# Time mix scan: key products and side products moved into the two waits for the unknowns, dense products regrouped by twos

## The chip, the cores and the metric

One core of a Trainium2 chip (a trn2 part) runs the whole program. The core has a matrix engine (TensorE, PE in the profile; its weight loads are PEld), a vector engine (VectorE, DVE), a scalar engine (ScalarE, ACT), GpSimd (POOL) and SyncE (SP), which issues most DMA transfers. The metric is device time in microseconds (us), the median of several runs of one launch. Everything is computed in 32-bit floating point. A matrix product of this type appears in the trace as two passes, so a count of "x2" in a row of the trace is one product, while a count of "x2" in a list of the program's order is two products.

## The reference, cut to what matters

The program computes a block with an RWKV-7 time mix and a sliding window attention, each with a convolutional feed-forward part, and then a second block with three more kinds of attention. The change touches only the time mix. Its core is a recurrence over 512 tokens for 16 heads of 64 values:

```python
def step(S, inp):
    r_t, d_t, k_t, v_t, a_t, b_t = inp
    sa = jnp.einsum('bhij,bhj->bhi', S, a_t)
    S = (S * d_t[:, :, None, :] + sa[..., None] * b_t[:, :, None, :]
         + v_t[..., None] * k_t[:, :, None, :])
    return S, jnp.einsum('bhij,bhj->bhi', S, r_t)

_, y = lax.scan(step, state0, tuple(seq_first(z) for z in (r_h, decay, k_h, v_h, vec_a, vec_b)))
```

The inputs of the recurrence come from dense products of the token mixes with weights (`r = xr @ w_rkv[0]`, `k = xk @ w_rkv[1]`, `v = xv @ w_rkv[2]`, decay, gate), and the output goes through a norm per head, a gate and the product with `w_o`.

## The kernel before, in words

The 16 heads are handled as 8 pairs (PAIRS = 8); a pair fills the 128 partitions, one head in each half of 64. The 512 tokens are 8 chunks of 64 (NC = 8, CH = 64). For each pair `TimeMix` does, on the matrix engine and in this order: `opening_tensor` (products of keys and queries within chunks, transpositions), `levels_tensor` (the inverse of a triangular matrix in five levels), and `scan_tensor`, the part that the change touches. Within each engine the order is the order in which the code is written; engines are tied together by semaphores (`S.done(ins, name)` signals a step, `wait_ge` waits for it).

All products with 64 x 64 weights use a quarter of the 128 x 128 array each. `PLACES` pairs input rows of one head with output rows of the other (the two quarters off the diagonal), and `HEADS` keeps input and output in the same half (the two quarters on it). One loop over either issues two products, one in each of two quarters.

The scan of pair n does this:

- The last block of the levels, called the B5 block here (L654 and L708), ends with the first half of the unknowns: `unknowns_tensor` (L708) for chunks 0 to 3 into bank 0. ScalarE copies bank 0 to `xu` (L925, signal "xu0"), and VectorE copies the last level's result (L1122, signal Z5_1).
- Both are waited for before the second half of the unknowns (L708, chunks 4 to 7, bank 1) and `to_state` of chunks 0 to 3 (L722), which need them. ScalarE copies bank 1 (L925, "xu1").
- That is waited for before `to_state` of chunks 4 to 7 (L722, done "mr1"). The key products (L742, `kt` by `vt`, bank 2, done "keys") are interleaved with these.
- The products called first (L754, bank 2, done "first") add to the key products. The side products (L751, `vt` by `ga`, bank 7, done "side") are interleaved with them. Key products and side products depend on nothing that the scan computes.
- Then come the state's steps c = 1 to 7. Each waits for VectorE's scaled state (L1154), and issues the next state's products (L767), and products for the output y (L772, L775).

Between these blocks stand the fills. `fill(i)` issues one dense product of 128 x 128 weights by 128 x 512 for the next pair (`dense_tensor`, part 12 + i; L530 for r, L540 for v, L546 and L548 for the gate); in the last pair it is one product of the output projection instead (L801). There are 15 fills, i = 0 to 14, in each scan. Two of them carry small sums for the next pair's keys behind them: `key_sum_tensor` (L554) and `key_spread_tensor` (L562), whose results VectorE uses in its own small steps (`key_unit`, L1065, and `b`, L1068, among them), which stand between its scaled states by the table `in_scan`.

Of the kernel before, what the change touches and what calls it, by code (L numbers as in the profile page):

```python
# [31 lines left out]
NC = T // CH  # L32
# [105 lines left out]
class Steps:  # L138
# [9 lines left out]
    def at(self, turn, name):  # L148
        return turn * len(self.names) + (self.index[name] + 1)
# [85 lines left out]
def refined(dve, v, r, done):  # L235
# [36 lines left out]
LEVEL_DVE = (["bonus", "gram_b0", "gram_k0", "z_first", "x_first", "gram_b1", "gram_k1"]  # L272
             + [f"{w}{lv}_{g}" for lv in LEVELS[:-1] for g in range(2) for w in "ZX"]
             + [f"Z{LAST}_0", f"Z{LAST}_1"])
SCAN_PE = ["xu0", "xu1", "mr0", "keys", "mr1", "side", "first"] + [f"state{c}" for c in range(1, NC - 1)] + ["y"]
SCAN_ACT = ["xu0", "xu1"]
SCAN_DVE = ["lasts", "m0", "r0", "m1", "r1"] + [f"state{c}" for c in range(1, NC)]
TAIL_PE = ["var", "spread"]
# [11 lines left out]
class TimeMix:  # L290
# [7 lines left out]
    def __init__(self, k):  # L298
# [9 lines left out]
        self.level_dve = Steps(k.sem("mix_level_dve"), LEVEL_DVE)  # L308
        self.scan_pe = Steps(k.sem("mix_scan_pe"), SCAN_PE)
        self.scan_act = Steps(k.sem("mix_scan_act"), SCAN_ACT)  # L310
# [401 lines left out]
    def scan_tensor(self, pe, n, fill):  # L712

        ps, S, V, A, L = self.k.ps, self.scan_pe, self.scan_dve, self.scan_act, self.level_dve
        vt, kt, ga = self.by_chunk(self.t["VT"]), self.by_chunk(self.t["KTM"]), self.ga

        def to_state(c):  # L720
            for rows in self.HEADS:
                ins = pe.matmul(ps[rows, c // 4, c % 4 * P:c % 4 * P + P], self.xu[rows, c, 0:CH],  # L722
                                ga[rows, c, 1:3, :].rearrange("p w t -> p (w t)"), start=True, stop=True)
            return ins

        def at(c):
            return slice(c * CH, c * CH + CH)

        fill(0)
        pe.wait_ge(L.sem, L.at(n, f"Z{LAST}_1"))  # L730
        pe.wait_ge(A.sem, A.at(n, "xu0"))
        for i in range(4):
            found = self.unknowns_tensor(pe, 4 + i)
            ins = to_state(i)
        S.done(found, "xu1")
        S.done(ins, "mr0")
        fill(1)
        pe.wait_ge(A.sem, A.at(n, "xu1"))
        for i in range(4):
            for c in (2 * i, 2 * i + 1):  # L740
                for rows, other in self.PLACES:
                    found = pe.matmul(ps[rows, 2, at(c)], kt[other, c, :], vt[other, c, :], start=c == 0, stop=True,  # L742
                                      skip_group_check=c > 0)
            ins = to_state(4 + i)
        S.done(found, "keys")
        S.done(ins, "mr1")
        fill(2)
        pe.wait_ge(S.sem, S.at(n, "keys"))
        for c in range(NC):
            for rows, other in self.PLACES:  # L750
                side = pe.matmul(ps[rows, 7, at(c)], vt[other, c, :], ga[other, c, 4, :], start=c == 0, stop=True,  # L751
                                 skip_group_check=c > 0)
            for rows in self.HEADS:
                ins = pe.matmul(ps[rows, 2, at(c)], ga[rows, c, 1, :], self.xu[rows, c, CH:P], start=False, stop=True,  # L754
                                skip_group_check=True)
        S.done(side, "side")
        S.done(ins, "first")
        fill(3)
        i = 4
        for c in range(1, NC):  # L760
            state = self.s[c % 2]
            pe.wait_ge(V.sem, V.at(n, f"state{c}"))
            if c == 1:
                pe.wait_ge(S.sem, S.at(n, "side"))
            if c < NC - 1:
                for rows in self.HEADS:
                    ins = pe.matmul(ps[rows, 2, at(c)], self.mr[rows, c, 0:CH], state[rows], start=False, stop=True,  # L767
                                    skip_group_check=True)
                S.done(ins, f"state{c}")
            for b in (0, 1) if c == 1 else (c,):  # L770
                for rows in self.HEADS:
                    ins = pe.matmul(ps[rows, 7, at(b)], self.xu[rows, b, CH:P], ga[rows, b, 2, :], start=False, stop=True,  # L772
                                    skip_group_check=True)
            for rows in self.HEADS:
                ins = pe.matmul(ps[rows, 7, at(c)], state[rows], self.mr[rows, c, CH:P], start=False, stop=True,  # L775
                                skip_group_check=True)
            if c == NC - 1:
                S.done(ins, "y")
            for _ in range(1 if c in (1, 3, 7) else 2):
                fill(i)  # L780
                i += 1

# [22 lines left out]
    def tensor(self, pe):  # L805
        self.out_left = list(self.OUT)
        self.start_tensor(pe)
        self.dense_tensor(pe, 0, 0, 8)
        self.gate_tensor(pe)
        self.dense_tensor(pe, 0, 8, 10)  # L810
        self.fold_tensor(pe)
        self.dense_tensor(pe, 0, 10, 13)
        pe.wait_ge(self.masks_loaded, 16)
        self.key_sum_tensor(pe, 0)
        self.dense_tensor(pe, 0, 13, 25)
        self.key_spread_tensor(pe, 0)
        self.dense_tensor(pe, 0, 25, 27)
        in_level = [(1, 0), (1, 1), (2, 1), (3, 0), (3, 1), (4, 0), (4, 1), (5, 0)]
        for n in range(PAIRS):
            more = n + 1 < PAIRS  # L820

            def last_fill(count):
                if not more:
                    for _ in range(count):
                        self.out_tensor(pe)

            def level_fill(lv, half):
                if n and (lv, half) == (2, 0):
                    self.spread_tensor(pe, n - 1)
                if (lv, half) in in_level:  # L830
                    if more:
                        first = 4 + in_level.index((lv, half))
                        self.dense_tensor(pe, n + 1, first, first + 1)
                    last_fill(1)

            def scan_fill(i):
                if more:
                    self.dense_tensor(pe, n + 1, 12 + i, 13 + i)
                    if i == 1:
                        self.key_sum_tensor(pe, n + 1)  # L840
                    if i == 4:
                        self.key_spread_tensor(pe, n + 1)
                last_fill(1)

            self.opening_tensor(pe, n)
            if more:
                self.dense_tensor(pe, n + 1, 0, 1)
            if n:
                self.var_tensor(pe, n - 1)
            if more:  # L850
                self.dense_tensor(pe, n + 1, 1, 4)
            self.levels_tensor(pe, n, level_fill)
            self.scan_tensor(pe, n, scan_fill)
        self.out_tensor(pe)
        self.var_tensor(pe, PAIRS - 1)
        for _ in range(2):
            self.out_tensor(pe)
        self.spread_tensor(pe, PAIRS - 1)
        while self.out_left:
            self.out_tensor(pe)  # L860
# [3054 lines left out]
```

## Time and profile before

| | |
|---|---|
| time before, median of 3 runs | 2184.67 us (2182.64 to 2185.25) |
| span of the profiled execution, first to last instruction | 2180.1 us |
| PE busy, share of the span | 2153.8 us, 99% |
| DVE busy | 1180.4 us, 54% |
| ACT busy | 757.1 us, 35% |
| the eight scans lie between | about 97.8 and 477 us of the span |

The span is 4.6 us below the median of the runs; the profile gives no other time of its own. A busy PE in this table is an engine that has a pass in flight, and the ends of passes are modelled, so what a block of products costs is read from the start of one block to the start of the next. The trace gives starts in us from the span's first instruction. The scan of the second pair, which is used below, lies between 149 and 173 us.

### The profile page before, as it was taken

The numbers are of one execution on the slowest core, as the hardware profiler recorded it, in microseconds if no ns is written. First come the engines' busy times: TensorE is split into PE (matmuls) and PEld (weight loads), VectorE is DVE, ScalarE is ACT, GpSimd is POOL, SyncE is SP. The second block draws the span as 40 slices with busy tenths as digits, with TensorE's granted clock in tenths as the row PEclk, the third lists the DMA queues.
The fourth block names the chain that finished last, engine by engine and source line by source line (L and its number), as shares of the span: only waits on it lengthen the run. The fifth ranks groups of instructions, "written<-read, shape, count | busy, mean of one in ns | idle before, by whom it ended". The sixth has DMA issues, their size and how long they took to land.

```text
span 2180.1 us, 38309 instructions
## 1 busy us (share of the span) xinstructions
PE 2153.8 (99%) x15064; PEld 1527.7 (70%) x15064; DVE 1180.4 (54%) x2724; ACT 757.1 (35%) x1719; POOL 5.3 (0%) x13
## 2 busy tenths in 40 slices
PE   7999999999999999999999999999999999999999
PEld 3555555558688888875486888888868556584557
DVE  7455545534766653354347666632758667443554
ACT  2444444433233320145432333200322453224553
POOL 0000000000000000000000000000000000000000
PEclk9999999999999999999999999999999999999999
DMA  3111111022222231211112222322241111221112
GB/s 119 63 35 35 35 35 35 31 82 86 77 97 77 96 125 54 92 39 40 59 58 94 80 93 80 101 107 81 82 100 68 49 40 58 78 78 39 35 44 78
DMA packets 25811, 150.01 MB, mean 69 GB/s; under 512 B 2912, under 2 KB 3808, under 8 KB 13120
## 3 DMA queue, kind: packets, MB, share of 16 engines
q1 hardware_dynamic: 24624, 144.28, 19.0%
q0 software_dynamic: 1040, 3.64, 1.3%
q8 instruction: 108, 1.77, 0.3%
q14 instruction: 39, 0.32, 0.0%
HBM read 145.32 MB, written 2.59 MB: 68 GB/s over the span
## 4 chain that ended last, share of the span: by engine, by line
PE 96%; DVE 2%; DMA 1%; issue 0%; ACT 0%; SPq 0%; DVEq 0%; ACTq 0%
PE banks L2107 20%; PE banks L1501 12%; PE banks L2820 9%; PE banks L2599 5%; PE banks L2449 4%; PE banks L1420 4%; PE banks L530 3%; PE banks L507 3%; PE banks L540 3%; PE banks L2077 3%; PE banks L1344 2%; PE banks L2483 2%; PE banks L646 2%; PE banks L1303 2%; PE banks L2461 2%; PE banks L3557 2%
## 5 line engine op out<-in xcount | busy, mean ns | idle before, releaser
L2107 PE MATMUL banks<-arena 128*128 128x256 f32 x2016 | 436.4, 379 | 0.0
L2107 PEld LDWEIGHTS banks<-arena 128*128 128x128 f32 x2016 | 381.8, 189 | 55.2 <-issue 1.0
L1501 PE MATMUL banks<-arena 128*128 128x256 f32 x1232 | 267.7, 378 | 0.3 <-DVE arena L1619 0.3
L1501 PEld LDWEIGHTS banks<-arena 128*128 128x128 f32 x1232 | 232.2, 189 | 34.1 <-issue 0.7
L2820 PE MATMUL banks<-arena 128*128 128x256 f32 x880 | 194.1, 380 | 0.0
L2820 PEld LDWEIGHTS banks<-arena 128*128 128x128 f32 x880 | 165.6, 189 | 30.2 <-issue 5.1
L2162 ACT ACTIVATE arena<-banks 128x256 f32<-128x256 f32 x180 | 69.3, 385 | 298.0 <-PE banks L2107 298.0
L2322 DVE SCALAR_TENSOR_TENSOR arena<-arena 128x511 f32<-128x511 f32 (+1 forms) x144 | 108.2, 751 | 74.6 <-ACT arena L2171 57.5
L2518 ACT ACTIVATE arena<-arena 128x128 f32<-128x128 f32 (+3 forms) x192 | 101.5, 530 | 123.9 <-DVE arena L2550 123.7
L2599 PE MATMUL banks<-arena 128*128 128x512 f32 x256 | 124.6, 614 | 0.0
L2550 DVE CUSTOM_DVE_ANT_0 arena<-banks,arena 128x256 f32<-128x256 f32 (+3 forms) x160 | 70.9, 472 | 84.0 <-PE banks L2449 83.9
L2306 DVE TENSOR_TENSOR arena<-arena 128x512 f32<-128x512 f32 x144 | 98.0, 691 | 22.7 <-PE banks L2107 11.3
L1619 DVE TENSOR_TENSOR arena<-arena 128x1408 f32<-128x1408 f32 x32 | 51.6, 1625 | 105.2 <-DMA arena<-down 83.4
L2449 PE MATMUL banks<-arena 64*128 64x256 f32 (+7 forms) x384 | 91.5, 446 | 0.3 <-DVE arena L2550 0.3
L1420 PE MATMUL banks<-arena 128*128 128x256 f32 x384 | 85.8, 379 | 0.0
L2461 PEld LDWEIGHTS banks<-arena 128*128 128x128 f32 x392 | 47.3, 141 | 52.4 <-issue 41.6
L1122 DVE COPY_PREDICATED arena<-arena,banks 128x256 f32<-128x256 int32 x80 | 35.6, 445 | 88.5 <-PE banks L654 88.5
L646 PEld LDWEIGHTS banks<-arena 64*64 64x64 f32 x1280 | 44.0, 134 | 56.4 <-DVE arena L1130 48.7
L2599 PEld LDWEIGHTS banks<-arena 128*128 128x128 f32 x256 | 44.2, 189 | 53.6 <-issue 51.5
L1420 PEld LDWEIGHTS banks<-arena 128*128 128x128 f32 x384 | 71.6, 189 | 9.8
L2505 ACT ACTIVATE arena<-banks 128x512 f32<-128x512 f32 (+3 forms) x144 | 60.7, 456 | 39.3 <-PE banks L2461 39.1
L1579 ACT ACTIVATE arena<-banks 128x256 f32<-128x256 f32 x30 | 11.6, 385 | 172.5 <-PE banks L1501 172.5
(363 smaller groups left out, 3296.9 us busy)
## 6 DMA issues: line engine op xcount, KB each, us to landing
arena<-up SPq DMA_DIRECT2D x44, 1024.0 KB, 4.8
arena<-down SPq DMA_DIRECT2D x16, 1408.0 KB, 6.3
arena<-w_mix SPq DMA_DIRECT2D x18, 512.0 KB, 3.6
arena<-o_in SPq DMA_DIRECT2D x8, 1024.0 KB, 4.9
arena<-q SPq DMA_DIRECT2D x8, 512.0 KB, 3.5
arena<-o_attn SPq DMA_DIRECT2D x4, 1024.0 KB, 4.8
arena<-e_gate SPq DMA_DIRECT2D x4, 1024.0 KB, 4.9
arena<-e_o SPq DMA_DIRECT2D x4, 1024.0 KB, 5.0
```

What stands on the lines that cost most here:

```text
L646: ins = pe.matmul(ps[other, 2 * g, 256 + i * CH:256 + i * CH + CH], self.ga[rows, c, 0, :], x[rows, c, :], start=True, stop=True)
L1420: return pe.matmul(k.ps[:, first_bank + 2 * s + m, half], k.ring[s][:, (m * KT + t) * P:(m * KT + t + 1) * P], bridge.xg[n][:, t, half], s ...
L1501: ins = pe.matmul(ps[:, bank, LO], w[:, t, :], x[:, t, :], start=first and t == 0, stop=t == last, skip_group_check=not first)
L2107: ins = pe.matmul(out, w[:, q, :], x[:, q, :], start=start and q == 0, stop=q == 3, skip_group_check=not start)
L2306: W.done(dve.tensor_tensor(self.s[name], x, y, op), name)
L2322: dve.scalar_tensor_tensor(conv[m][:, shift:T], self.row[m][:, 0:T - shift], self.k.vec("conv", col + tap), conv[m][:, shift:T], ALU.mult, ...
L2449: self.scored.done(pe.matmul(self.k.ps[:, w, 0:k1 - k0], part.query(n, w, b), part.key(n, w, k0, k1), start=True, stop=True), "x")
L2461: ins = pe.transpose(self.k.ps[:, bank, o:o + P], p[:, i * P:i * P + P], self.ident)
L2518: self.exped.done(act.activation(p, raw, ACT.Exp, bias=self.col("max", c, w), scale=-1.0, accum_out=self.col("sum", c, w)), "x")
L2550: self.masked.done(dve.tensor_tensor_reduce(raw, source, first, scale, sinks(2 * n + w) if part.window else 3e38, ALU.add, ALU.min, self.c ...
L2599: ins = pe.matmul(k.ps[:, 6 + n % 2, :], k.ring[slot][:, t * P:t * P + P], k.h[:, t, :], start=t == 0, stop=t == KT - 1)
L2820: ins = pe.matmul(out, w[:, q, :], x[:, q, :], start=start and q == 0, stop=q == 3, skip_group_check=not start)
```

## The change: what moves

The key products move ahead of the first wait, in place of fill 0, and stand there alone (L731 after the change). The side products move ahead of the second wait, in place of fill 1, and stand there alone (L743). What remains of the two blocks that they leave, `to_state` of chunks 4 to 7 and the products called first, stands alone too. The fills that stood between are renumbered: fill 0 comes after `to_state` of chunks 4 to 7, fill 1 after the products called first, and steps c = 1 to 6 get two fills each, step 7 one. `key_sum_tensor` follows fill 0, not fill 1, and `key_spread_tensor` follows fill 5, not fill 4. No product is added or removed. VectorE's and ScalarE's order is untouched.

```diff
-SCAN_PE = ["xu0", "xu1", "mr0", "keys", "mr1", "side", "first"] + ...
+SCAN_PE = ["xu0", "keys", "xu1", "mr0", "side", "mr1", "first"] + ...
...
-        fill(0)
+        for c in range(NC):
+            for rows, other in self.PLACES:
+                ins = pe.matmul(ps[rows, 2, at(c)], kt[other, c, :], vt[other, c, :], start=c == 0, stop=True,
+                                skip_group_check=c > 0)
+        S.done(ins, "keys")
         pe.wait_ge(L.sem, L.at(n, f"Z{LAST}_1"))
         pe.wait_ge(A.sem, A.at(n, "xu0"))
...
-        fill(1)
+        for c in range(NC):
+            for rows, other in self.PLACES:
+                ins = pe.matmul(ps[rows, 7, at(c)], vt[other, c, :], ga[other, c, 4, :], start=c == 0, stop=True,
+                                skip_group_check=c > 0)
+        S.done(ins, "side")
         pe.wait_ge(A.sem, A.at(n, "xu1"))
         for i in range(4):
-            for c in (2 * i, 2 * i + 1):
-                for rows, other in self.PLACES:
-                    found = pe.matmul(ps[rows, 2, at(c)], kt[other, c, :], vt[other, c, :], ...)
             ins = to_state(4 + i)
-        S.done(found, "keys")
         S.done(ins, "mr1")
-        fill(2)
+        fill(0)
         pe.wait_ge(S.sem, S.at(n, "keys"))
         for c in range(NC):
-            for rows, other in self.PLACES:
-                side = pe.matmul(ps[rows, 7, at(c)], vt[other, c, :], ga[other, c, 4, :], ...)
             for rows in self.HEADS:
                 ins = pe.matmul(ps[rows, 2, at(c)], ga[rows, c, 1, :], self.xu[rows, c, CH:P], ...)
-        S.done(side, "side")
         S.done(ins, "first")
-        fill(3)
-        i = 4
+        fill(1)
+        i = 2
...
-            for _ in range(1 if c in (1, 3, 7) else 2):
+            for _ in range(1 if c == NC - 1 else 2):
...
-                    if i == 1:
+                    if i == 0:
                         self.key_sum_tensor(pe, n + 1)
-                    if i == 4:
+                    if i == 5:
                         self.key_spread_tensor(pe, n + 1)
```

**The first wait.** The matrix engine's order from the end of the B5 block to the start of the second half of the unknowns, before:

```order
L654 MATMUL banks<-arena 64x64 x2
L708 MATMUL banks<-arena 64x128 x2
L530 MATMUL banks<-arena 128x512
L708 MATMUL banks<-arena 64x128 x2
L722 MATMUL banks<-arena 64x128 x2
```

and after:

```order
L654 MATMUL banks<-arena 64x64 x2
L708 MATMUL banks<-arena 64x128 x2
L731 MATMUL banks<-arena 64x64 x16
L708 MATMUL banks<-arena 64x128 x2
L722 MATMUL banks<-arena 64x128 x2
```

The dense product (L530) has gone, and the 16 key products stand in its place.

**The second wait and the two blocks behind it.** The matrix engine's order from the last products of the second half of the unknowns, before (L554 is the key sum, L742 the key products, L751 the side products, L754 the products called first):

```order
L708 MATMUL banks<-arena 64x128 x2
L722 MATMUL banks<-arena 64x128 x2
L530 MATMUL banks<-arena 128x512
L554 MATMUL banks<-arena 128x2 x4
L742 MATMUL banks<-arena 64x64 x4
L722 MATMUL banks<-arena 64x128 x2
L742 MATMUL banks<-arena 64x64 x4
L722 MATMUL banks<-arena 64x128 x2
L742 MATMUL banks<-arena 64x64 x4
L722 MATMUL banks<-arena 64x128 x2
L742 MATMUL banks<-arena 64x64 x4
L722 MATMUL banks<-arena 64x128 x2
```

where a dense product follows, and then eight times L751 x2, L754 x2; and after:

```order
L708 MATMUL banks<-arena 64x128 x2
L722 MATMUL banks<-arena 64x128 x2
L743 MATMUL banks<-arena 64x64 x16
L722 MATMUL banks<-arena 64x128 x8
L530 MATMUL banks<-arena 128x512
L554 MATMUL banks<-arena 128x2 x4
L754 MATMUL banks<-arena 64x64 x16
L530 MATMUL banks<-arena 128x512
```

The side products (now L743), `to_state` of chunks 4 to 7 (L722) and the products called first (L754) are three blocks, each in two quarters of the array only.

**The state's first steps.** The matrix engine's order from step c = 1 to step c = 3, before (L562 is the key spread):

```order
L767 MATMUL banks<-arena 64x64 x2
L772 MATMUL banks<-arena 64x64 x4
L775 MATMUL banks<-arena 64x64 x2
L530 MATMUL banks<-arena 128x512
L562 MATMUL banks<-arena 64x128 x8
L767 MATMUL banks<-arena 64x64 x2
L772 MATMUL banks<-arena 64x64 x2
L775 MATMUL banks<-arena 64x64 x2
L540 MATMUL banks<-arena 128x512 x2
L767 MATMUL banks<-arena 64x64 x2
```

and after (the same lines are one lower):

```order
L766 MATMUL banks<-arena 64x64 x2
L771 MATMUL banks<-arena 64x64 x4
L774 MATMUL banks<-arena 64x64 x2
L530 MATMUL banks<-arena 128x512 x2
L766 MATMUL banks<-arena 64x64 x2
L771 MATMUL banks<-arena 64x64 x2
L774 MATMUL banks<-arena 64x64 x2
L530 MATMUL banks<-arena 128x512
L540 MATMUL banks<-arena 128x512
L562 MATMUL banks<-arena 64x128 x8
L766 MATMUL banks<-arena 64x64 x2
```

Step 1 has two dense products behind it, not one, and the key spread has moved from behind step 1 to behind step 2. By the start of step 4 both versions have issued fills 0 to 7.

## Rows read from the trace of the kernel before

**Rows 1.** The page's busy time by engine, and the chain that ended last.

```profile
PE 2153.8 (99%) x15064; PEld 1527.7 (70%) x15064; DVE 1180.4 (54%) x2724; ACT 757.1 (35%) x1719; POOL 5.3 (0%) x13
...
PE 96%; DVE 2%; DMA 1%; issue 0%; ACT 0%; SPq 0%; DVEq 0%; ACTq 0%
```

**Rows 2.** Waits of PE from 98 to 480 us: total, times, longest.

```profile
PE banks L646 <- ACT arena L952: 1.2, 1, 1.2
```

**Rows 3.** Timeline of PE, second pair: start us, us, engine, line, tile, passes.

```profile
150.20 1.12 PE L530 MATMUL banks<-arena 128*128 128x512 f32 x2
151.25 0.33 PE L708 MATMUL banks<-arena 64*64 64x128 f32 x2
...
152.29 1.12 PE L530 MATMUL banks<-arena 128*128 128x512 f32 x2
153.25 0.95 PE L554 MATMUL banks<-arena 128*128 128x2 f32 x8
154.13 0.27 PE L742 MATMUL banks<-arena 64*64 64x64 f32 x2
...
155.26 1.13 PE L530 MATMUL banks<-arena 128*128 128x512 f32 x2
156.31 0.27 PE L751 MATMUL banks<-arena 64*64 64x64 f32 x2
...
157.40 1.12 PE L530 MATMUL banks<-arena 128*128 128x512 f32 x2
```

**Rows 4.** Timeline of PE, second pair, the state's steps 1 to 4.

```profile
158.46 0.33 PE L767 MATMUL banks<-arena 64*64 64x64 f32 x4
...
159.07 1.13 PE L530 MATMUL banks<-arena 128*128 128x512 f32 x2
160.13 1.09 PE L562 MATMUL banks<-arena 128*64 128x128 f32 x16
161.15 0.33 PE L767 MATMUL banks<-arena 64*64 64x64 f32 x4
...
161.65 1.99 PE L540 MATMUL banks<-arena 128*128 128x512 f32 x4
163.56 0.33 PE L767 MATMUL banks<-arena 64*64 64x64 f32 x4
...
165.11 0.33 PE L767 MATMUL banks<-arena 64*64 64x64 f32 x4
```

**Rows 5.** Timeline of PE: blocks in two quarters of the array alone.

```profile
131.78 0.62 PE L646 MATMUL banks<-arena 64*64 64x64 f32 x14
...
176.65 2.04 PE L590 MATMUL banks<-arena 64*64 64x64 f32 x96
178.62 0.70 PE L507 MATMUL banks<-arena 128*128 128x512 f32 x1
```

**Rows 6.** Timeline of ACT: the two copies of the unknowns.

```profile
150.32 0.60 ACT L925 ACTIVATE arena<-banks 128x512 f32<-128x512 f32 x1 [0.98 <-PE banks L708]
...
152.40 0.60 ACT L925 ACTIVATE arena<-banks 128x512 f32<-128x512 f32 x1 [0.90 <-PE banks L722]
```

**Rows 7.** Timeline, all engines: a fill that ends just before its release.

```profile
144.62 1.13 PE L530 MATMUL banks<-arena 128*128 128x512 f32 x2
...
145.23 0.45 DVE L1130 STREAM_TRANSPOSE arena<-arena 128x256 f32<-128x256 f32 x1
...
145.73 0.27 PE L646 MATMUL banks<-arena 64*64 64x64 f32 x2
...
146.36 1.12 PE L530 MATMUL banks<-arena 128*128 128x512 f32 x2
```

**Rows 8.** Timeline of DVE: the second step behind the key spread.

```profile
162.50 0.69 DVE L1068 SCALAR_TENSOR_TENSOR arena<-arena 128x512 f32<-128x512 f32 x1
```

**Rows 9.** The chain that ended last, from 1550 us on: start, us, what.

```profile
1557.62 0.55 PE banks L1420 x2
...
1558.19 7.54 DMA arena<-e_mid
```

More of the change, by code:

```diff
@@ L274 @@
              + [f"Z{LAST}_0", f"Z{LAST}_1"])
-SCAN_PE = ["xu0", "xu1", "mr0", "keys", "mr1", "side", "first"] + [f"state{c}" for c in range(1, NC - 1)] + ["y"]
+SCAN_PE = ["xu0", "keys", "xu1", "mr0", "side", "mr1", "first"] + [f"state{c}" for c in range(1, NC - 1)] + ["y"]
 SCAN_ACT = ["xu0", "xu1"]
@@ L736, in scan_tensor @@
         S.done(ins, "mr0")
-        fill(1)
+        for c in range(NC):
[3 more added lines that the diff above has]
+        S.done(ins, "side")
         pe.wait_ge(A.sem, A.at(n, "xu1"))
         for i in range(4):
-            for c in (2 * i, 2 * i + 1):
-                for rows, other in self.PLACES:
-                    found = pe.matmul(ps[rows, 2, at(c)], kt[other, c, :], vt[other, c, :], start=c == 0, stop=True,
-                                      skip_group_check=c > 0)
             ins = to_state(4 + i)
-        S.done(found, "keys")
         S.done(ins, "mr1")
-        fill(2)
+        fill(0)
         pe.wait_ge(S.sem, S.at(n, "keys"))
         for c in range(NC):
-            for rows, other in self.PLACES:
-                side = pe.matmul(ps[rows, 7, at(c)], vt[other, c, :], ga[other, c, 4, :], start=c == 0, stop=True,
-                                 skip_group_check=c > 0)
             for rows in self.HEADS:
```

## The prediction, made before the changed kernel ran

> **What bounds the kernel now.** I read the page's busy time and its chain first: the matrix engine is busy for 99% of the span, and the chain that ended last is 96% matrix engine [rows 1]. So the first question is whether it ever waits in the time mix, where the change is. The list of waits of that engine from 98 to 480 us, which takes in all eight scans, has one entry, 1.2 us once [rows 2]. Nothing else is waited for there, neither the unknowns' copies nor VectorE's states: the fills cover all of them. The scan is bound by how fast the matrix engine gets through its blocks. A wait that is covered better therefore gives nothing, and each change in the engine's own work counts in full. The timeline of the engine shows what each block takes, from its start to the start of the next [rows 3, 4]. The other pairs repeat the pattern, so I price one pair and multiply by 8.
>
> **What blocks cost.** A fill alone takes 1.06 us (157.40 to 158.46) [rows 3, 4], two together 1.91 (161.65 to 163.56) [rows 4]. So a further dense product costs 0.86 and entering and leaving the dense kind costs 0.20. A step of the state has three lots of two products, that is six times "one pair of passes in two quarters", and takes 0.50 (161.15 to 161.65); step 1 has eight and takes 0.61 (158.46 to 159.07) [rows 4]. The difference gives 0.055 to 0.06 for a pair of passes; I use 0.058, and 0.15 is left for entering and leaving the small kind. The interleaved block of side and first products has 64 passes and takes 1.09 (156.31 to 157.40) [rows 3]. With 0.15 taken off, that is 0.93 or 16 times 0.058: here four passes run in the time of two, since side products use the quarters off the diagonal and the products called first use those on it.
>
> So the question that decides the case is what 16 products take when they stand in two quarters alone. Rows answer it. A block of L646 alone (off the diagonal, like keys and side products) has seven pairs of passes that start within 0.40 us: it runs 0.62, and its last pass takes 0.22 of that; the first interval is a longer one, the other five are near 0.058 [rows 5]. The transpositions (L590) have 96 passes: 64 in four quarters interleaved, 32 in two alone. They take 1.97 (176.65 to 178.62) [rows 5]. At 0.058 for a slot of two or four passes that is 16 + 16 slots, 1.86, and 0.11 to 0.15 around it. If the 32 had run at the rate of four quarters, it would be 24 slots and 1.54. So 16 products in two quarters alone take 16 slots, 0.93 us, as much as 32 products in four.
>
> **The change part by part, one scan.**
>
> 1. Key products alone: +0.93. Before, they cost almost nothing. Their block with `to_state` takes 1.13 (154.13 to 155.26) [rows 3]. `to_state` of four chunks has 8 slots of 128 columns; the block of the second unknowns and `to_state`, also 8 such slots, takes 1.04 (151.25 to 152.29) [rows 3]. So without the keys the block is about 1.04, and 0.09 goes. Net +0.84.
> 2. Side products alone: +0.93. Without them the block of the products called first still has 16 slots, 0.93 + 0.15 = 1.08 against 1.09. Net +0.92.
> 3. Alternations between dense and small: before, 11 groups of fills stand among small blocks (fills 0, 1, 2, 3, 4, 5-6, 7, 8-9, 10-11, 12-13, 14), after it 9 (0, 1, 2-3, 4-5, 6-7, 8-9, 10-11, 12-13, 14). Each that goes saves 0.20 + 0.15 = 0.35: -0.70.
> 4. The number of fills, key sum and key spread: unchanged, 0. They only move.
>
> The sum is +0.84 + 0.92 - 0.70 = +1.06 a scan.
>
> I check it by writing the new timeline of the second pair out. The B5 block ends, without the 0.15 that opens a dense product, at 150.20 - 0.15 = 150.05. Keys to 150.98. Second unknowns and `to_state` (1.04 less 0.15) to 151.87. Side products to 152.80. `to_state` of four chunks, 1.04 with its opening, to 153.84. Fill 0 and the key sum (152.29 to 154.13, 1.84) to 155.68. The products called first, 1.08, to 156.76; fill 1 to 157.82; step 1 to 158.43; two fills to 160.34; step 2 to 160.84; two fills and the key spread (1.91 and 160.13 to 161.15, 1.02) to 163.77; step 3 to 164.27; two fills to 166.18. There step 4 starts, with fills 0 to 7 issued, as it does at 165.11 before [rows 4]. That is +1.07. From step 4 on the orders are the same.
>
> **Are the waits still covered?** The first copy of the unknowns starts at 150.32 and takes 0.60 [rows 6], so it ends at 150.92. A release takes about 0.05: a transposition on VectorE ends at 145.68, and the product that needs it starts at 145.73 [rows 7]. So the second unknowns may start at 150.97, and the keys end at 150.98. The second copy starts 1.15 after the block that feeds it (151.25 to 152.40) [rows 3, 6]: now 150.98 + 1.15 = 152.13, done at 152.73, released at 152.78, against side products that end at 152.80. Both covers are just long enough, with 0.01 to 0.02 us to spare. What if they aren't? Those rows have such a case: a fill takes 1.11 where 1.06 is usual, and the block behind it takes 0.63 (145.73 to 146.36) [rows 7], hardly more than 16 passes by pairs would (0.47 + 0.15). So a wait that shows costs its own length and little else.
>
> The same numbers give a floor. `to_state` of chunks 4 to 7 can't start before 152.78 whatever the keys and side products take, because of the two copies in a row. If they cost nothing at all, the scan would not be shorter by more than 0.02. Only the block of the products called first could still gain, 0.46 if two quarters alone ran at four quarters' rate. So one scan lies between +0.6 and +1.07 by the work, and above that by waits that show.
>
> **The state's steps.** The key spread now ends just ahead of step 3, and VectorE's `key_unit` and `b` wait for it ahead of the scaled state of step 4. Before, the spread's passes end at 161.22 (160.13 and 1.09) [rows 4] and `b` ends at 163.19 [rows 8], so at most 1.97 later, with the state of step 3 in between. Step 4 comes 0.50 + 1.91 = 2.41 after the spread. A scaled state of under 0.3 us fits in between: cost 0. If it didn't, 0.1 to 0.3 a scan would come on top.
>
> **Two rules of the Trainium skill.** The row shows 0.35 us for an alternation between dense and small blocks [rows 3, 4]. The Trainium skill, "TensorEngine Tiling (Array Packing)", section "Key Properties", says that changing the tiling mode drains the engine, and that different tiles run in parallel. By the first half alone the change would be a gain, 0.70 a scan or 5.6 us; the second half is what it loses, and the rows price it higher. The same page, section "Gotcha 1: PSUM Pressure", says that different row tiles can't access one PSUM bank at the same time. The two quarters of a key product's pair lie in different row halves and write one bank; the transposed operands of L590 do so too, and their 1.97 us leave no room for passes one by one [rows 5]. By the rule keys and side products would take 1.86 each.
>
> **Rivals.**
>
> - A: a pause empties the engine, so each of the two waits that are barely covered costs an opening of 0.15 after all. +0.30 a scan, +1.37 in all, 8 x 1.37 = 11.0: 2195.6 us. For it: the covers have 0.02 to spare. Against it: [rows 7], where the block after a pause is no longer. 12%.
> - B: two quarters alone run at four quarters' rate. Floor as above, +0.6 a scan, 4.8: 2189.5. Against it: [rows 5]. 5%.
> - C, not slower: a later transfer takes the delay up. In the second block the chain passes through a transfer of 7.54 us [rows 9]. If its start were fixed in time and not tied to the matrix engine, up to 7.5 of the 8.5 us would go into it, and the time would be 2185.7 or, with a second such place, that of before. It decides from the point where the matrix engine has to stand and wait for that load. Against it: the transfer starts 0.02 us after products of the matrix engine end (1557.62 and 0.55, then 1558.19) [rows 9], so it is released by them and shifts with them. 5%.
> - D, faster: an alternation costs more than the 0.35 read, because ends of passes are modelled. To bring the sum to 0 it would have to be 0.88 each. The starts in [rows 3, 4] do not have room for that. 2%; 2183 us.
> - E: passes of one bank go one by one (the last rule above): +1.86 a scan more, 8 x 2.9 = 23: 2208. 1%.
>
> **How the numbers follow.** The forecast is 8 x 1.06 = 8.5 us. The span was 2180.1 and the median 2184.67, so the profiled execution stands 4.6 below the runs; the difference is added to the median: 2193.2 us. 75% for this case, whose own range is 2191.5 to 2194.8 from 0.05 a scan of reading error and the 1.3 us by which the runs spread around their median. What a measurement of this kernel can tell from no change is about 0.2%, 4.4 us, so "slower" begins at 2189.1. Slower: 75 + 12 + 1 and half of B, 90%. Same: the rest of B and C, 8%. Faster: 2%. The range for 8 in 10 takes in the forecast's own range, A's and B's edge: 2190.0 to 2196.0.
>
> **What would show it right or wrong.** In the profile after, keys alone (L731) and side products alone (L743) take 0.9 to 0.95 each from their first start to the next block's; `to_state` alone and the products called first 1.0 to 1.1 each; the stretch from the end of the B5 block to step 4 is 16.1 long, not 15.1; the matrix engine's waits from 98 to 490 us stay under 3 us in total; and the eight scans together are 8 to 9 us longer, with nothing regained behind them. It is wrong if keys alone take near 0.5 (B), if waits for the copies (L925) of over 0.1 each show in front of L708 and L722 (A, or a copy that comes later than read), or if the span behind the mix shrinks (C).

## The result, and the profile after

| | before | after |
|---|---|---|
| median of the runs | 2183.65 us (2182.45 to 2185.25, 4 runs) | 2193.7 us (2191.99 to 2194.93, 4 runs) |
| ratio, 95% interval | | 1.0048 (1.0036 to 1.006) |
| span of the profiled execution | 2180.1 us | 2193.1 us |
| PE busy | 2153.8 us, 99% | 2165.0 us, 99% |

The change makes the kernel 10 us slower; 2193.2 was forecast. The page after, busy time and chain, answers to [rows 1]:

```profile
PE 2165.0 (99%) x15064; PEld 1544.5 (70%) x15064; DVE 1180.4 (54%) x2724; ACT 757.0 (35%) x1719; POOL 5.3 (0%) x13
...
PE 97%; DVE 2%; DMA 0%; ACT 0%; issue 0%; DVEq 0%; SPq 0%; ACTq 0%
```

The matrix engine has the same 15064 passes and is busy 11.2 us longer, and VectorE and ScalarE have done the same work in the same time. So nothing new is computed and no other engine has become the bound: the same products take the matrix engine longer (some 3 of the 11.2 us are a lower clock ahead of the scans, see below). Its waits from 95 to 500 us, the view of [rows 2]:

```profile
PE banks L646 <- ACT arena L951: 1.2, 1, 1.2
PE banks L654 <- issue: 0.4, 2, 0.2
PE banks L554 <- ACT arena L915: 0.3, 1, 0.3
```

No wait for the unknowns' copies or for the state is among them, so the two moved blocks cover the two waits as far as this view can show. The timeline of the second pair, which answers to [rows 3, 4]; start, us, engine, line, tile, passes:

```profile
154.54 0.33 PE L708 MATMUL banks<-arena 64*64 64x128 f32 x2
...
155.48 1.09 PE L731 MATMUL banks<-arena 64*64 64x64 f32 x32
156.44 0.33 PE L708 MATMUL banks<-arena 64*64 64x128 f32 x2
...
157.34 1.09 PE L743 MATMUL banks<-arena 64*64 64x64 f32 x31
158.22 0.33 PE L722 MATMUL banks<-arena 64*64 64x128 f32 x2
...
159.25 1.13 PE L530 MATMUL banks<-arena 128*128 128x512 f32 x2
160.21 0.95 PE L554 MATMUL banks<-arena 128*128 128x2 f32 x8
161.09 1.15 PE L754 MATMUL banks<-arena 64*64 64x64 f32 x32
162.16 1.12 PE L530 MATMUL banks<-arena 128*128 128x512 f32 x2
163.22 0.33 PE L766 MATMUL banks<-arena 64*64 64x64 f32 x4
...
168.16 1.09 PE L562 MATMUL banks<-arena 128*64 128x128 f32 x16
169.18 0.33 PE L766 MATMUL banks<-arena 64*64 64x64 f32 x4
...
171.59 0.33 PE L766 MATMUL banks<-arena 64*64 64x64 f32 x4
```

A block's time is read to the start of the next one, as before. The keys alone (L731) take 0.96, the side products alone (L743) 0.88, `to_state` of four chunks alone 1.03 (158.22 to 159.25) and the products called first 1.07 (161.09 to 162.16). The 0.88 ends early because the first two passes of `to_state`, which use the other two quarters, start at 158.22, just ahead of the last side pass (158.25, left out here). The width itself is read inside a block: L731 runs 1.09 and its last pass takes 0.22 of that, so 16 pairs of passes start within 0.87, one every 0.058. Step 1 starts at 163.22 and step 4 at 171.59. Counted from the first L708 of the B5 block (149.17 before, 154.54 after), these are the distances in the two timelines, with those that the written-out forecast gives from the same block:

| from the B5 block | before | forecast | after |
|---|---|---|---|
| to step 1 | 9.29 | 8.65 | 8.68 |
| to step 4 | 15.94 | 17.01 | 17.05 |

Before and after, the same distance to step 4 returns within 0.02 us in the first seven scans. The copies of the unknowns stand close to where they were expected, as in [rows 6]; timeline of ACT, same columns:

```profile
155.69 0.60 ACT L924 ACTIVATE arena<-banks 128x512 f32<-128x512 f32 x1 [0.98 <-PE banks L708]
...
157.57 0.60 ACT L924 ACTIVATE arena<-banks 128x512 f32<-128x512 f32 x1 [0.70 <-PE banks L722]
```

The first copy ends at 156.29 and its user (L708) starts at 156.44, 0.15 later and 0.09 behind the start of the last key pass, where 0.06 is usual; the second ends at 158.17 and its user (L722) starts at 158.22, 0.05 later. VectorE's steps behind the key spread, which answer to [rows 8]:

```profile
170.08 0.69 DVE L1067 SCALAR_TENSOR_TENSOR arena<-arena 128x512 f32<-128x512 f32 x1
170.69 0.28 DVE L1153 TENSOR_SCALAR arena<-banks,arena 128x64 f32<-128x64 f32 x1
```

The scaled state for step 4 is ready at 170.97 and needed at 171.59: no stall, as costed.

**Where 13.0 us of span come from.** The profiled executions differ by more than the medians. The whole is accounted for in three stretches. Ahead of the first scan, 4.1 us: its B5 block starts at 97.80 before and at 101.94 after. From there to the same block of the eighth pair (455.24 and 467.58), and on to its step 6 (18.95 and 20.06 later): 8.2 + 1.1 = 9.3. Behind it -0.4 is left. The 4.1 us are not the change's, since all of its instructions stand behind them. They are mostly the clock. The same stretch of both kernels; columns as in the windows of a profile, the granted clock third from the end:

```profile
68.00:82.00 14.00, 12.54 (x264) 7.75 (x260) 8.51 (x13) 4.99 (x10) 0.00 (x0) 1.00 0.12 40
```

```profile
68.00:82.00 14.00, 12.54 (x187) 8.36 (x186) 8.61 (x13) 3.62 (x7) 0.00 (x0) 0.76 0.01 1
```

The first row is before, the second after: after, the clock fell to its lower level (1.2 GHz) for some 7 us (24% of 14 us are missing, at half speed), from within a stretch in which the engine stood for 1.5 us waiting for VectorE. The same pause stands in the profile before, and there the clock stayed. About 1 us more of the 4.1 was lost near 24 us, at the start of the program. So I compare scans with scans from here on: the period from pair to pair is a clean measure, and the median of the runs is a blurred one.

### The profile page after: what moved, and what is told of

Read it like the earlier page. It is cut to its first block, busy times and chain, and to the rows that moved or that the text cites. A ratio compares the mean times of both kernels' runs of the same rounds, so it can differ in the third digit from the quotient of the medians.

```text
span 2193.1 us, 38309 instructions
## 1 busy us (share of the span) xinstructions
PE 2165.0 (99%) x15064; PEld 1544.5 (70%) x15064; DVE 1180.4 (54%) x2724; ACT 757.0 (35%) x1719; POOL 5.3 (0%) x13
## 4 chain that ended last, share of the span: by engine, by line
PE 97%; DVE 2%; DMA 0%; ACT 0%; issue 0%; DVEq 0%; SPq 0%; ACTq 0%
PE banks L2106 20%; PE banks L1500 12%; PE banks L2819 9%; PE banks L2598 5%; PE banks L2448 4%; PE banks L1419 4%; PE banks L530 3%; PE banks L507 3%; PE banks L540 3%; PE banks L2076 3%; PE banks L1343 2%; PE banks L2482 2%; PE banks L646 2%; PE banks L1302 2%; PE banks L2460 2%; PE banks L3556 2%
## 5 line engine op out<-in xcount | busy, mean ns | idle before, releaser
L2305 DVE TENSOR_TENSOR arena<-arena 128x512 f32<-128x512 f32 x144 | 98.1, 691 | 22.8 <-PE banks L2106 11.2
```

The source lines that it names most:

```text
L2305: W.done(dve.tensor_tensor(self.s[name], x, y, op), name)
```

## The experiments

My theory was that of the prediction: each 64 x 64 product occupies a quarter of the array for one slot of 0.058 us a pass, products in other quarters run beside it, an alternation between dense and small blocks costs 0.35, and the two copies set a floor. The experiments are told by subject: keys alone, side products alone, bare waits and the regrouping alone ran first, then four quarters, keys twice and split fills, and the regrouping with side products ahead was added to them. Rivals were a cost that a wait hides, an alternation that costs little, and a loss that comes only from both moves together. Medians are given beside the kernel before on the same chip; the period is the distance between the B5 blocks of neighbouring pairs, as it stands in most of the third to sixth pairs (51.26 before, 52.35 after).

**Keys alone moved.**

```diff
-        fill(0)
+        for c in range(NC): ...   # the 16 key products, done "keys"
...
-            for c in (2 * i, 2 * i + 1): ...   # taken out of the block of to_state
-        fill(2)
+        fill(1)
-        fill(3)
-        i = 4
+        fill(2)
+        i = 3
-            for _ in range(1 if c in (1, 3, 7) else 2):
+            for _ in range(1 if c in (6, 7) else 2):
```

> Only the key products move, alone into the first wait in place of fill 0; the side products stay interleaved with the products called first. Dense products are in 10 groups a scan (0, 1, 2, then two by two, 13, 14). Theory (width and alternations): keys alone cost 0.93 us in two quarters of the array and give 0.09 back, one alternation of 0.35 goes: +0.49 us a scan, +3.9 us on the kernel before; keys alone take 0.93 to 0.96 from their first start to the next block's. Rival (the side products' move is what costs, the keys' is free, because their time lies in a wait): no more than -0.35 + 0 a scan, -2.8 us.

Measured: 2187.14 us against 2182.49 (+4.7), ratio 1.0021 (1.0012 to 1.003), and a period of 51.81, +0.55 a scan. The timeline of PE:

```profile
151.34 1.09 PE L731 MATMUL banks<-arena 64*64 64x64 f32 x32
152.29 0.33 PE L708 MATMUL banks<-arena 64*64 64x128 f32 x2
...
153.33 1.13 PE L530 MATMUL banks<-arena 128*128 128x512 f32 x2
154.38 1.09 PE L722 MATMUL banks<-arena 64*64 64x128 f32 x16
155.40 1.12 PE L530 MATMUL banks<-arena 128*128 128x512 f32 x2
```

Keys alone take 0.95 to the next block, and the block that they left 1.02 where 1.13 was before. The sign and nearly the size are those of the theory; the rival with a free cover falls.

**Side products alone moved.**

```diff
-        fill(1)
+        for c in range(NC): ...   # the 16 side products, done "side"
-        fill(2)
+        fill(1)
...
-                side = pe.matmul(...)   # taken out of the block of the products called first
-        fill(3)
-        i = 4
+        fill(2)
+        i = 3
-            for _ in range(1 if c in (1, 3, 7) else 2):
+            for _ in range(1 if c in (6, 7) else 2):
```

> Only the side products move, alone into the second wait in place of fill 1; the key products stay interleaved with the second half of to_state. 10 groups of dense products a scan. Theory (width and alternations): +0.92 - 0.35 = +0.57 us a scan, +4.6 us on the kernel before. Together with the keys' move alone (+3.9) the sum is the whole change (+8.5). Rival (the side products' time is hidden in the wait): -0.35 a scan, -2.8 us. If the two parts hurt only together (two covers that are just too short), both are near 0.

Measured: 2187.12 us against 2182.49 (+4.6), ratio 1.0021 (1.0012 to 1.003), a period of 51.83 or 51.85 (51.98 at either end of the row of scans), +0.57 a scan. Side products alone take 0.93 and the block called first is still 1.07:

```profile
153.11 1.10 PE L739 MATMUL banks<-arena 64*64 64x64 f32 x32
154.04 0.23 PE L746 MATMUL banks<-arena 64*64 64x64 f32 x2
...
156.97 1.15 PE L755 MATMUL banks<-arena 64*64 64x64 f32 x32
158.04 0.70 PE L530 MATMUL banks<-arena 128*128 128x512 f32 x1
```

The two parts add up: 0.55 + 0.57 = 1.12 a scan against 1.09 for both. So each move loses by itself, and together they do no further harm.

**The changed kernel with nothing in the waits.**

```diff
-        for c in range(NC): ...   # keys alone, in the first wait
-        for c in range(NC): ...   # side products alone, in the second wait
...
+            for c in (2 * i, 2 * i + 1): ...   # keys beside to_state, as before
+            for rows, other in self.PLACES:   # side products beside those called first, as before
```

> The changed kernel, but key and side products stand again in the interleaved blocks where they cost nothing; the two waits for the unknowns have nothing in them. Theory: the two copies in a row are a floor. The matrix engine stands still for 0.92 (150.05 to 150.97 on the clock of the second pair before) and again about 0.91, which is what the moved products took; the blocks take 1.13 and 1.09 again: +0.05 to +0.1 a scan against the changed kernel, so +9 to +10 us against before. Rival (the loss is the products' width alone and the waits are short or overlapped): 1.8 us a scan less than the changed kernel, about -6 us against before.

Measured: 2193.03 us against 2182.49, ratio 1.0046 (1.0032 to 1.006), a period of 52.47 to 52.48, +0.12 on the changed kernel: a little more than the theory's +0.05 to +0.1, and far from the rival's -1.8 a scan. PE's waits, and the two places in its timeline, with the first copy in that of ACT:

```profile
PE banks L708 <- ACT arena L923: 6.3, 8, 0.8
PE banks L740 <- ACT arena L923: 5.5, 8, 0.7
```

```profile
156.16 0.60 ACT L923 ACTIVATE arena<-banks 128x512 f32<-128x512 f32 x1 [0.98 <-PE banks L708]
...
156.91 0.33 PE L708 MATMUL banks<-arena 64*64 64x128 f32 x2 [0.79 <-ACT arena L923]
...
158.69 0.27 PE L740 MATMUL banks<-arena 64*64 64x64 f32 x2 [0.68 <-ACT arena L923]
```

The B5 block's first L708 starts at 155.02 here. So the two users of the copies start 1.89 and 3.67 behind it; in the changed kernel it is 1.90 and 3.68. That is the floor: with nothing in the waits the next blocks start only 0.01 sooner. The products that fill them cost next to nothing where they stand, and the 0.96 and 0.88 of the changed kernel are as much the length of the waits as the width of the products. The first copy ends at 156.76 and the engine starts 0.15 later here too, with nothing before it in flight; the prediction took 0.05 for that release, from another place. Why the first release takes longer than the second wasn't tested. The loss is the dense work that they displaced: a dense product in the wait did work that costs 0.86 us elsewhere, while keys and side products had been nearly free where they were.

**Four quarters instead of two.** The diff leaves out one wait: the side products, which write the same bank 7, wait for the spare ones.

```diff
         for c in range(NC):
+            for rows in self.HEADS:
+                spare = pe.matmul(ps[rows, 7, at(c)], kt[rows, c, :], vt[rows, c, :], start=c == 0, stop=True, ...)
             for rows, other in self.PLACES:
                 ins = pe.matmul(ps[rows, 2, at(c)], kt[other, c, :], vt[other, c, :], ...)
```

> The changed kernel with 16 spare products on the diagonal (keys by values of the same rows, into bank 7, overwritten by the side products afterwards, so nothing of the result changes) interleaved with the 16 key products in the first wait. Theory (each quarter of the array works by itself): 32 products in four quarters take the 0.93 us of 16 in two; the spare ones are free, 0 to +0.05 a scan, within 1 us of the changed kernel (about +10 against before). Rival (64 x 64 products cost what they cost one by one, 0.058 a product, whichever quarter they use): +0.93 a scan, +7.4 us on the changed kernel.

Measured: 2195.06 us against 2183.17 (+11.9), ratio 1.0051 (1.0035 to 1.0066), where the changed kernel is 10.0 above its own runs of the kernel before: 1.8 us more, not the 7.4 of the rival, but not within the 1 us of the theory either. The scans differ here. In pairs 3 and 4 the spare products (L731) are free: step 1 comes 8.68 behind the B5 block, as in the changed kernel, with the four quarters side by side; L734 are the keys:

```profile
205.49 0.22 PE L734 MATMUL banks<-arena 64*64 64x64 f32 x2
205.50 0.22 PE L731 MATMUL banks<-arena 64*64 64x64 f32 x2
205.55 0.22 PE L734 MATMUL banks<-arena 64*64 64x64 f32 x2
205.55 0.22 PE L731 MATMUL banks<-arena 64*64 64x64 f32 x2
```

Pairs of either kind start 0.06 apart, as they do alone. In other pairs the engine stood still with nothing in the profile that it waited for, up to 1.8 us at a time, as here in the second pair:

```profile
153.28 0.27 PE L734 MATMUL banks<-arena 64*64 64x64 f32 x2 [0.20 <-issue]
```

So the spare products cost nothing where no such stop intervenes. From the first B5 block to step 6 of the eighth pair, this kernel takes 4.3 us more than the changed one in the profiled executions (390.0 against 385.7); pairs 3 and 4 add none of it, and the stop of 1.8 us lies in the eighth. The stops are taken up below.

**The keys twice in two quarters.**

```diff
-        for c in range(NC):
-            for rows, other in self.PLACES: ...
+        for turn in range(2):
+            for c in range(NC):
+                for rows, other in self.PLACES: ...
```

> The changed kernel with the 16 key products issued twice in a row in the first wait, in the same two quarters (the second turn overwrites the first). Theory: a further 16 products in two quarters alone, +0.93 a scan, +7.4 us on the changed kernel (about +17 against before), and 1.86 to 1.9 us from the first key product to the second half of the unknowns. Rival (their time lies in the wait for the copy and does not count): less than +0.3 a scan.

Measured: 2201.76 us against 2183.17 (+18.6), ratio 1.0087 (1.0071 to 1.0102), so 8.5 us more than the changed kernel's 10.0. The period is 53.22 or 53.23 in four of six pairs, +0.87, and 53.90 and 54.12 in the other two, with stops of "issue" kind again.

```profile
152.53 1.97 PE L732 MATMUL banks<-arena 64*64 64x64 f32 x62
154.29 0.33 PE L722 MATMUL banks<-arena 64*64 64x128 f32 x2
...
154.39 0.28 PE L708 MATMUL banks<-arena 64*64 64x128 f32 x2
```

The second half of the unknowns (L708) starts 1.86 behind the first key product, as expected. Sixteen further products in two quarters cost 0.87 us a scan; 0.03 of the 0.06 missing from 0.93 is slack, since one turn of keys ended that much ahead of the floor (0.96 to the next block), and the first passes of `to_state` (L722) start among the last of the keys. Next to the 16 spare products on the diagonal, which cost 0 in a clean scan, this settles the disputed price: the wait isn't long enough to hide a second turn, and products in the idle quarters add nothing.

**Fills split, to price an alternation.**

```diff
                 S.done(ins, f"state{c}")
+            if c in (2, 4, 5, 6):
+                fill(i)
+                i += 1
             for b in (0, 1) if c == 1 else (c,):
...
-            for _ in range(1 if c in (1, 3, 7) else 2):
+            for _ in range(1):
```

> The kernel before; in the state's steps 2, 4, 5 and 6 the two fills that stood together are split: the first stands between the next state's products and the products for y, the second behind those. Same products, no new wait, four alternations more in each scan. Theory: 0.35 each (0.20 around the dense product, 0.15 around the small block), +1.38 a scan, +11 us on the kernel before. Rival (an alternation costs 0.1, which is all that the regrouping alone gained a scan): +0.4 a scan, +3.2 us.

Measured: 2193.64 us against 2183.17, ratio 1.0047 (1.0031 to 1.0062), a period of 52.62 to 52.64 (51.26 before), +1.37 for four alternations, 0.34 each. The timeline of step 4, in two parts (L767, then L775 and L778):

```profile
167.81 0.33 PE L767 MATMUL banks<-arena 64*64 64x64 f32 x4
168.07 1.12 PE L540 MATMUL banks<-arena 128*128 128x512 f32 x2
169.13 0.33 PE L775 MATMUL banks<-arena 64*64 64x64 f32 x4
169.29 0.28 PE L778 MATMUL banks<-arena 64*64 64x64 f32 x4
169.51 1.12 PE L540 MATMUL banks<-arena 128*128 128x512 f32 x2
170.56 0.33 PE L767 MATMUL banks<-arena 64*64 64x64 f32 x4
```

Step 4 to step 5 takes 2.75 (167.81 to 170.56), where two fills together and one block took 0.50 + 1.91 = 2.41 [rows 4].

**The regrouping alone.**

```diff
         S.done(ins, "mr1")
-        fill(2)
         pe.wait_ge(S.sem, S.at(n, "keys"))
...
-        fill(3)
-        i = 4
+        fill(2)
+        i = 3
...
-            for _ in range(1 if c in (1, 3, 7) else 2):
+            for _ in range(1 if c in (6, 7) else 2):
```

> The kernel before with the fills regrouped only: fills 0 and 1 stay in the two waits, key and side products stay interleaved, no dense product stands between to_state of chunks 4 to 7 and the products called first, fill 2 stands behind those, and the state's steps 1 to 5 have two each, 6 and 7 one. Ten groups, not 11. Theory: one alternation less, -0.35 us a scan, less up to 0.05 for the wait for the last key product, which now comes right behind it: -0.30 to -0.35 a scan, -2.4 to -2.8 us, 0.1% faster than before, and this is the good part of the change. Rival (an alternation costs nothing, since matrix engine work only moves): 0. Second rival: a stall of more than 0.3 at the wait for the keys or for the first state, 0 or slower.

Measured: 2181.91 us against 2182.49, ratio 0.9998 (0.9989 to 1.0007), no difference that the runs can tell; a period of 51.15, -0.11 a scan. I had expected -0.30 to -0.35. The timeline shows where the rest went:

```profile
156.47 0.22 PE L742 MATMUL banks<-arena 64*64 64x64 f32 x1
156.47 0.27 PE L722 MATMUL banks<-arena 64*64 64x128 f32 x1
156.48 0.22 PE L742 MATMUL banks<-arena 64*64 64x64 f32 x1
156.76 0.27 PE L750 MATMUL banks<-arena 64*64 64x64 f32 x2
```

The last key pass (L742) starts at 156.48 and takes 0.22; the block that waits for the keys starts 0.06 after its end. Small blocks follow each other at 0.06 from start to start, here it is 0.28: 0.22 of the 0.35 saved go into this wait. The dense product taken out of this place had been its cover.

**The regrouping, side products two chunks ahead.** The regrouped kernel's changes to the fills are left out of this diff.

```diff
-        pe.wait_ge(S.sem, S.at(n, "keys"))
-        for c in range(NC):
+        for c in range(2):
             ...   # side products of chunks 0 and 1
+        pe.wait_ge(S.sem, S.at(n, "keys"))
+        for c in range(NC):
+            ...   # side products of chunk c + 2
             for rows in self.HEADS: ...   # products called first, chunk c
```

> The regrouped kernel (10 groups, no dense product ahead of the products called first) with the side products two chunks ahead of the products called first, so that four pairs of them run while the last key product finishes. In the regrouped kernel's profile the engine started the first block 0.28 us after the last pass before it, where 0.06 is usual: the wait for the key products takes 0.22 of the 0.35 saved. Theory: the stall of 0.22 goes, 0.12 to 0.23 of side products in two quarters alone come instead, as fewer pairs then run in four: 0 to -0.1 a scan against the regrouped kernel, -1 to -2 us against before. Rival (the gap is not the wait for the keys): no change in the gap, +0.2 a scan against the regrouped kernel.

Measured: 2181.37 us against 2183.17, ratio 0.9992 (0.9983 to 1.0001), a period of 51.15, the same as without it.

```profile
155.05 0.22 PE L742 MATMUL banks<-arena 64*64 64x64 f32 x1
155.10 0.40 PE L749 MATMUL banks<-arena 64*64 64x64 f32 x8
155.34 0.27 PE L754 MATMUL banks<-arena 64*64 64x64 f32 x2
```

The gap is gone (155.05 to 155.10), so it was the wait for the keys, and the four pairs of side products ahead (L749) take 0.24 in two quarters, which gives it all back. Each against its own runs of the kernel before, the two versions stand at -0.6 and -1.8 us and the changed kernel at +10.0. By their periods both are 0.11 a scan faster than before, 0.9 us; the runs don't resolve that. A release of the keys in two halves might save the stall without that price. It wasn't tried.

## Why the prediction was right, by its own steps

- **What bounds the kernel.** Right. No wait for a copy or a state shows in the profile before or after, and the change counts through the matrix engine's own work. After the change, though, the engine goes on within 0.01 us of the floor at both waits, so it is bound there by its work and by the copies alike.
- **Keys and side products alone, +0.93 each.** Right: 0.88 and 0.96 to the next block in the profile after, each just outside the 0.9 to 0.95 that was named. That distance alone can't tell width from wait, since the bare waits are as long; the starts inside the block (0.058 apart) and the second turn of the keys (+0.87) can. The net for both moves was put at +0.84 and +0.92; measured one at a time, with one alternation gone in each, they are +0.55 and +0.57 a scan, where the terms give +0.49 and +0.57.
- **Alternations, -0.35 each.** Right: 0.34 by four added ones. It is no gain for free, though. Where the dense product also covered a wait, taking it out gave back 0.22 of 0.35. In the changed kernel fill 0 stands ahead of the products called first and that wait stays covered.
- **The sum, +1.06 a scan.** The timeline from the B5 block to step 4 grew by 1.11, forecast 1.07; the steady period by 1.09. Of the difference, the keys start 0.94 behind the B5 block's first L708, where 0.88 was forecast. Over eight scans it is 9.3 us instead of 8.5, and outside the 8 to 9 that was named. Eight times 1.09 are 8.7; most of the rest lies between the seventh and the eighth pair, whose distance grew by 1.48 (49.69 to 51.17) and has two waits of kind "issue" in it, 0.4 together, and in the first two distances (52.60 and 52.45 against 52.35 later), where no wait is listed and the cause stays open.
- **Covers just long enough.** Right. The bare waits show both floors, 0.01 us ahead of where the next blocks start in the changed kernel. The forecast had those starts 1.81 and 3.63 behind the B5 block, measured 1.90 and 3.68: the release of the first copy takes 0.15, not 0.05. The keys' later start hides all but 0.03 of it.
- **The two rules of the Trainium skill.** The drain of the Trainium skill's "Key Properties" (page "TensorEngine Tiling (Array Packing)") is consistent with the 0.34 an alternation. The same page's "Gotcha 1: PSUM Pressure", that different row tiles can't access one bank at the same time, would have made keys alone 1.86. They took 0.96 in the profile after, so in these runs pairs in two row halves of one bank went side by side.
- **The rivals.** A (an opening after each pause, +0.30): fell, the scan grew by 1.09 to 1.11 and not by 1.37, the blocks behind bare waits start at the floor and the bare kernel is only 0.12 a scan slower, 0.10 of which is the wider block of keys and `to_state` (1.13 against 1.03). B fell with the keys twice. C fell: behind the last scan the changed kernel takes 0.4 us less, where C needed up to 7.5. D fell with the split fills. E fell as above.
- **The median.** 2193.7 against 2193.2, inside the likeliest case's own range. The medians differ by 10.0 us, forecast 8.5, and the scans account for 9.3 in the profiled executions. Part of the agreement of the two totals is luck: the lower clock ahead of the first scan, seen in this profile, and the extra 0.8 us of the scans were not in the sum, and the median before came down by 1 us with the fourth run.

## What to carry to other kernels

A cover for a wait should be work that costs as much elsewhere as it does there. Small products that already run in the idle quarters of the array beside others are nearly free (0.02 to 0.11 us for 16 products here), and alone 16 of them take 16 slots (0.93 us). As the filling of a wait they were worth hardly more than nothing: with both waits left empty the scan was only 0.12 us longer. The profile hides the mistake, since the engine looks equally busy. When two blocks are joined to save an alternation (0.34 us here), look first whether what stood between them covered a release.

## What the runs showed of the hardware that was not expected

- In the two kernels with 16 more small products in the first wait, the matrix engine stopped now and then with no semaphore open, which the profile calls "issue". With 32 products in four quarters it is one stop of 1.8 us and several of 0.2 to 0.6, with the keys twice up to 0.6, and some pairs of either kernel took 0.6 to 0.9 us more than their neighbours. In the other kernels that kind adds up to 0.4 us at most between 95 and 500 us, and before there is none. What the engine waits for there stayed open.
- The granted clock fell to the lower level for up to 7 us from within the same 1.5 us pause, ahead of the first scan, in some profiles (0.76 from 68 to 82 us in the changed kernel and in the one with bare waits, 0.88 in the regrouped one) and not in the others (1.00). The code up to there is the same in all of them. At 0.76 it moves the first scan by some 3 us and says nothing of a change.
